# A hybrid Fourier and attention layer with 32 experts on one core: TensorE's work ahead of the first expert reordered, the first pick split, and the last gate and up unit loaded and multiplied by column halves

### Which function is being tuned?

```python
def rmsnorm(x, g, eps=NORM_EPS):
    return x * lax.rsqrt(jnp.mean(x * x, axis=-1, keepdims=True) + eps) * g

def fourier_mixer(u, w_mix):          # (1, 256, 512): 4 groups of 128 channels
    ug = u.reshape(b, s, FOURIER_GROUPS, FOURIER_CH)
    f = jnp.fft.fftn(ug, axes=(1, 3), norm="ortho").real
    return jnp.einsum("bsgc,gcd->bsgd", f, w_mix).reshape(b, s, FOURIER_WIDTH)

def windowed_gqa(q, k, v, sinks, rel_bias):   # 8 query heads, 2 kv heads of 64, window 128
    ...
    scores = jnp.where(valid, scores * HEAD_DIM ** -0.5 + bias, -1e30)
    m = jnp.maximum(jnp.max(scores, axis=-1, keepdims=True), sink)
    p = jnp.exp(scores - m)
    return (p / (jnp.sum(p, axis=-1, keepdims=True) + jnp.exp(sink - m))) @ v

def moe_ffn(h, ...):                  # 32 experts, the top 4 of each token, all in float32
    top_vals, top_idx = lax.top_k(h @ w_router + b_router, TOP_K)
    gates = jax.nn.softmax(top_vals, axis=-1)
    # for every chosen (token, expert):
    gu = xb @ w_gate_up[e] + b_gate_up[e]           # 1024 -> 2048
    g, up = jnp.minimum(gu[:, ::2], 7.0), jnp.clip(gu[:, 1::2], -7.0, 7.0)
    y = (g * jax.nn.sigmoid(g * 1.702) * (up + 1.0)) @ w_down[e] + b_down[e]
    ...

def reference(x, ...):                # x: (1, 256, 1024) float32
    z = rmsnorm(x, norm1) @ w_in                    # -> Fourier 512 | q 512 | k 128 | v 128
    mix = concat([rmsnorm(fourier_mixer(u, w_fourier), g_fourier_out),
                  rmsnorm(windowed_gqa(q, k, v, sinks, rel_bias), g_attn_out)])
    x = x + mix @ w_out
    return x + moe_ffn(rmsnorm(x, norm2), ...)
```

### Which lines change?

At the start, norm1 gets a semaphore of its own, and PE turns only norm1 into columns before x; the other norm vectors are turned behind the fifth block of the input projection. The gate and up biases are loaded later and turned into columns by PE between the transposes of tile 1 (ACT's copy of them moves with it). The transposes of the probabilities are split in two, with projection matmuls between the halves, the router of tile 0 comes ahead of the output projection of tile 1, and both first accumulator starts come ahead of the ranks of tile 1. The trip counts are computed ahead of the first rows. The first pick runs half of its columns, then the first gate and up unit, then the other half; the gate columns come behind all four units. The last expert's last gate and up unit is loaded as two column halves of 1 MB and multiplied half by half; the scatter of the expert before it moves from ahead of that unit into the middle of the last down projection.

```diff
...
     dn = [sb(f"dn{q}", [UNIT], F32, 128 + 16 * q) for q in range(DN_UNITS)]
-    b_gu_rows = sb("b_gu_rows", [DE], F32, 58.0625)
+    b_gu_rows = sb("b_gu_rows", [DE], F32, 161)
...
     ident_in = sem("ident_in")
-    const_in, rows_in, misc_in, bgu_in, wf_in = (sem(n) for n in ("const_in", "rows_in", "misc_in", "bgu_in", "wf_in"))
+    const_in, norm_in, rows_in, misc_in, bgu_in, wf_in, bdown_in = (sem(n) for n in ("const_in", "norm_in", "rows_in", "misc_in", "bgu_in", "wf_in", "bdown_in"))
     x_in = [sem(f"x_in{h}") for h in range(2)]
...
     hot_ready, scat_ps, scat_sb, pool_step, moe_step, scattered, pool_turn, last_rows = (sem(n) for n in ("hot_ready", "scat_ps", "scat_sb", "pool_step", "moe_step", "scattered", "pool_turn", "last_rows"))
+    last_gu_in = sem("last_gu_in")
     final_sb = [sem(f"final_sb{h}") for h in range(2)]
...
-    BOUND = (E // 2 - 1, E // 2 - 3, E - 1, E // 2)
-    MOST = (E * PASSES // 2 - 1, E * PASSES // 2 - 3, E * PASSES - 1, E * PASSES // 2)
+    BOUND = (E // 2 - 1, E // 2 - 2, E - 1, E // 2)
+    MOST = (E * PASSES // 2 - 1, E * PASSES // 2 - 2, E * PASSES - 1, E * PASSES // 2)
...
+    T_BANKS = ((2, 3), (0, 1))
...
             sp.dma_start(w_out_sb[i * HD:(i + 1) * HD, G:KD, :], rows.rearrange("(c d) n -> d c n", d=HD)).then_inc(wouta_in, 16)
-        sp.dma_start(b_gu_rows[0:2 * E, :], b_gate_up[0].rearrange("e (a n) -> (e a) n", a=2)).then_inc(bgu_in, 16)
         sp.dma_start(w_router_sb[:, :, :].rearrange("p (k r) n -> p k (r n)", r=2), w_router[0].rearrange("(k p r) n -> p k (r n)", p=P, r=2)).then_inc(late_in, 16)
...
             load_dn(sp, 0, u)
-        sp.wait_ge(s["bgu_ps"], 1)
         sp.wait_ge(s["score_sb"], 8)
...
         sp.wait_ge(s["four_ps"], 2)
-        sp.dma_start(b_down_sb[0:E, :], b_down[0]).then_inc(late_in, 16)
+        sp.dma_start(b_gu_rows[0:2 * E, :], b_gate_up[0].rearrange("e (a n) -> (e a) n", a=2)).then_inc(bgu_in, 16)
         sp.wait_ge(s["projf_ps"], 2 * NT)
...
         load_gu(sp, 1, GU_UNITS - 1, GU_RING - 1)
+        sp.wait_ge(s["bgu_ps"], 1)
+        sp.dma_start(b_down_sb[0:E, :], b_down[0]).then_inc(bdown_in, 16)
...
             next_gu(MIXED, p, range(2 - p, GU_UNITS))
-        with sp.Fori(MIXED + 1, last_pair) as g:
+        last_but_one = load_count(sp, 1)
+        with sp.Fori(MIXED + 1, last_but_one) as g:
             for p in range(2):
...
                 next_gu(g, p)
+        next_dn(last_but_one, 0)
+        next_gu(last_but_one, 0)
+        next_dn(last_but_one, 1)
+        next_gu(last_but_one, 1, range(GU_UNITS - 1))
...
+        sp.wait_ge(gu_used, 2 * GU_UNITS * last_but_one + 2 * GU_UNITS)
+        for a, done in enumerate((last_gu_in, gu_in[GU_RING - 1])):
+            sp.dma_start(gu[GU_RING - 1][:, :].rearrange("p (r n) -> p r n", r=2)[:, :, a * D:(a + 1) * D],
+                         w_gu_v[E - 1, GU_UNITS - 1].rearrange("p (r n) -> p r n", r=2)[:, :, a * D:(a + 1) * D]).then_inc(done, 16)
         for q in range(LAST_DN):
...
         rsqrt(rstdf, ssf, NT)
-        for n, (dst, src) in enumerate(((rstda, ssa), (rstd2, ss2))):
-            for t in range(NT):
-                pool.wait_ge(s["ss_ready"], 4 + 2 * n + t)
+        for t in range(NT):
+            for n, (dst, src) in enumerate(((rstda, ssa), (rstd2, ss2))):
+                pool.wait_ge(s["ss_ready"], 4 + 2 * t + n)
                 rsqrt(dst[:, t:t + 1], src[:, t:t + 1], 1)
...
         a.dma_start(ident, consts[:, 0:P]).then_inc(ident_in, 16)
-        for at, n, v in ((0, KD, norm1), (COL_F, G, g_fourier_out)):
-            a.dma_start(rows_sb[at:at + n, :], v.rearrange("l (a p) -> (l a) p", p=P)).then_inc(rows_in, 16)
+        a.dma_start(rows_sb[0:KD, :], norm1.rearrange("l (a p) -> (l a) p", p=P)).then_inc(norm_in, 16)
+        a.dma_start(rows_sb[COL_F:COL_A, :], g_fourier_out.rearrange("l (a p) -> (l a) p", p=P)).then_inc(rows_in, 16)
         a.dma_start(rows_sb[COL_A:COL_Q, :].rearrange("c (i d) -> c i d", i=HKV), g_attn_out[0].rearrange("(i c d) -> c i d", i=HKV, d=HD)).then_inc(rows_in, 16)
...
-        a.wait_ge(s["bgu_ps"], 1)
-        for j in range(2):
-            copy(b_gu[:, j, :].rearrange("p (c m) -> p m c", m=4),
-                 bank[0][:, 2 * P * j:2 * P * (j + 1)].rearrange("p (m c) -> p m c", m=4)).then_inc(s["bgu_sb"], 1)
...
         transposed_probs(1)
-        squares_a(1)
...
             a.wait_ge(s["x2t_ps"], 2 * t + b + 1)
-            copy(x2_t[:, 4 * b:4 * b + 4, t * P:(t + 1) * P], bank[2 * t + b][:, :].rearrange("p (k n) -> p k n", k=4)).then_inc(s["x2t_sb"], 1)
+            copy(x2_t[:, 4 * b:4 * b + 4, t * P:(t + 1) * P], bank[T_BANKS[t][b]][:, :].rearrange("p (k n) -> p k n", k=4)).then_inc(s["x2t_sb"], 1)
...
         transposed(0, 1)
+        squares_a(1)
         second_norm(0, (0, 1), ss2[:, 0:1])
...
         second_norm(1, (1,), ss2_half[:, 1:2])
+        a.wait_ge(s["bgu_ps"], 1)
+        for j in range(2):
+            copy(b_gu[:, j, :].rearrange("p (c m) -> p m c", m=4),
+                 bank[2][:, 2 * P * j:2 * P * (j + 1)].rearrange("p (m c) -> p m c", m=4)).then_inc(s["bgu_sb"], 1)
         exps_of_logits(1)
...
         v.wait_ge(s["pe_small"], 1)
-        step(nc.vector.tensor_copy(cols[:, :], bank[2][:, 0:NCOLS]))
+        step(nc.vector.tensor_copy(cols[:, 0:KD], bank[2][:, 0:KD]))
...
                 v.wait_ge(s["pe_small"], 2)
+                nc.vector.tensor_copy(cols[:, KD:NCOLS], bank[2][:, KD:NCOLS])
                 nc.vector.tensor_copy(ext_sb[0:HQ, :], bank[3][0:HQ, :]).then_inc(s["dve_small"], 1)
...
         nc.vector.tensor_scalar(iota1[:, :], c("iota")[:, 0:SLOTS], 1.0, None, ALU.add)
-        v.wait_ge(late_in, 16 * 2)
+        v.wait_ge(late_in, 16)
         nc.vector.tensor_tensor(w_router_sb[:, :, :], w_router_sb[:, :, :], cols[:, COL_2:NCOLS].unsqueeze(2).broadcast_to([P, KD, E]),
...
         fourier_rows(0)
+        fourier_rows(1)
         attended(0)
-        fourier_rows(1)
         attention_sum(0)
-        attended(1)
         attention_norm(0)
-        attention_sum(1)
-        attention_norm(1)
...
             for h in halves:
-                v.wait_ge(s["rstd_ready"], 4 + t)
+                v.wait_ge(s["rstd_ready"], 4 + 2 * t)
                 v.wait_ge(s["proj_ps"], 2 * t + h + 1)
...
-            v.wait_ge(s["rstd_ready"], 6 + t)
+            v.wait_ge(s["rstd_ready"], 5 + 2 * t)
             v.wait_ge(s["logit_ps"], t + 1)
-            step(nc.vector.scalar_tensor_tensor(out=lg[:, t, :], in0=bank[2 * t][:, 0:E], scalar=rstd2[:, t:t + 1], in1=b_router_sb,
+            step(nc.vector.scalar_tensor_tensor(out=lg[:, t, :], in0=bank[T_BANKS[t][0]][:, 0:E], scalar=rstd2[:, t:t + 1], in1=b_router_sb,
                                                 op0=ALU.mult, op1=ALU.add))
...
             v.wait_ge(s["sel_ready"], t + 1)
-            step(nc.vector.scalar_tensor_tensor(out=key[:, t, :], in0=bank[1][:, t * E:(t + 1) * E], scalar=1.0, in1=sel[:, t, :],
+            step(nc.vector.scalar_tensor_tensor(out=key[:, t, :], in0=bank[3][:, t * E:(t + 1) * E], scalar=1.0, in1=sel[:, t, :],
                                                 op0=ALU.add, op1=ALU.mult))
...
-        def rows(g, banks=(3, 0)):
...
-            for b in range(2):
+        def rows(g, banks=(3, 0), halves=range(2)):
...
+            for b in halves:
                 v.wait_ge(rows_ps, 2 * g + (b + 1))
...
         second_rows(0, (0, 1))
+        attended(1)
+        attention_sum(1)
         v.wait_ge(s["sq_done"], 5)
...
         choose(0)
-        second_rows(1, (0,))
-        weights(0)
+        attention_norm(1)
+        second_rows(1, (0, 1))
         places(0)
-        second_rows(1, (1,))
         v.wait_ge(s["x2t_ps"], 4)
-        nc.vector.tensor_copy(x2_t[:, 4:8, P:2 * P], bank[3][:, :].rearrange("p (k n) -> p k n", k=4)).then_inc(s["x2t_last"], 1)
+        nc.vector.tensor_copy(x2_t[:, 4:8, P:2 * P], bank[T_BANKS[1][1]][:, :].rearrange("p (k n) -> p k n", k=4)).then_inc(s["x2t_last"], 1)
         v.wait_ge(s["sq_done"], 7)
...
         v.wait_ge(s["total_ps"], 1)
-        nc.vector.tensor_reduce(n_max[0:1, 0:1], bank[2][0:1, 0:E], AX_X, ALU.max).then_inc(s["total_read"], 1)
-        weights(1)
...
+        step(nc.vector.tensor_reduce(n_max[0:1, 0:1], bank[2][0:1, 0:E], AX_X, ALU.max))
+        for b in range(1, PASSES):
+            ins = nc.vector.tensor_scalar(n_max[0:1, b:b + 1], n_max[0:1, 0:1], float(SLOTS * b), float(E // 2), ALU.is_gt, ALU.mult)
+        step(ins)
+        step(nc.vector.tensor_reduce(n_max[0:1, 0:1], n_max[0:1, 1:PASSES], AX_X, ALU.add))
+        for n, (per, add) in enumerate(((1, E // 2 - 1), (1, E // 2 - 2), (2, E - 1), (1, E // 2))):
+            ins = nc.vector.tensor_scalar(trips[0:1, n:n + 1], n_max[0:1, 0:1], float(per), float(add), ALU.mult, ALU.add)
+        ins.then_inc(s["trips_ready"], 1)
+        rows(0, (0, 3), range(1))
...
+        for t in range(NT):
+            weights(t)
         v.wait_ge(s["consts_made"], 1)
...
```

(124 more changed lines are left out.)

### What does the profiler show before the change?

How to read it: one execution, slowest core, us unless ns; L and a number is a source line. 1 busy time by engine, 2 the same in 40 slices (tenths; PEclk the granted TensorE clock), 3 DMA queues, 4 the chain that set the end, 5 groups by cost and what they waited for, 6 DMA issues and landing times.

```text
span 1033.2 us, 12250 instructions
## 1 busy us (share of the span) xinstructions
PE 979.9 (95%) x4607; PEld 416.5 (40%) x4607; DVE 205.9 (20%) x500; ACT 124.5 (12%) x268; POOL 100.5 (10%) x184
## 2 busy tenths in 40 slices
PE   7999999999989899898989899999999999898997
PEld 4764534343434334343434334343434343332432
DVE  1473412121212111121212101121212121110212
ACT  1052011111101101011101100101111101110111
POOL 0100101010101001010100101010101010010000
PEclk9999899999999999999999989999999999999999
DMA  8994599999999999999999999999999999999995
GB/s 327 277 413 173 190 429 428 428 427 428 429 429 429 428 428 429 428 428 428 429 429 429 428 429 427 422 426 430 429 429 426 428 429 431 427 428 429 428 429 237
DMA packets 34242, 417.79 MB, mean 404 GB/s; under 512 B 4412, under 2 KB 6092, under 8 KB 9396
## 3 DMA queue, kind: packets, MB, share of 16 engines
q1 hardware_dynamic: 34032, 417.52, 96.3%
q10 hardware_dynamic: 196, 0.08, 0.0%
HBM read 416.52 MB, written 1.06 MB: 404 GB/s over the span
## 4 chain that ended last, share of the span: by engine, by line
PE 64%; DMA 32%; DVE 1%; SPq 1%; issue 1%; ACT 0%; POOL 0%; ACTq 0%; DVEq 0%
PE bank L1116 23%; DMA gu<-in_w_gate_up_dram 18%; PE bank L1150 17%; DMA dn<-in_w_down_dram 14%; PE bank L1087 6%; PE bank L1128 4%; PE bank L982 3%; PE bank L1139 3%; PE bank L897 1%; PE bank L898 1%; PE bank L1161 1%; PE bank L920 1%; SPq L245 1%; DMA rows_sb<-in_norm_dram 0%; PE bank L1170 0%
## 5 line engine op out<-in xcount | busy, mean ns | idle before, releaser
L1116 PE MATMUL bank<-gu,xe 128*64 128x512 f32 x2048 | 448.8, 593 | 16.3 <-DMA gu<-in_w_gate_up_dram 16.3
L1116 PEld LDWEIGHTS bank<-gu,xe 128*64 128x64 f32 x2048 | 150.2, 137 | 309.2 <-issue 278.6
L1150 PE MATMUL bank<-dn,ae 128*64 128x512 f32 x992 | 232.8, 622 | 21.2 <-DMA dn<-in_w_down_dram 21.2
L799 DVE TENSOR_TENSOR guf<-bank,b_gu 128x512 f32<-128x512 f32 x64 | 44.0, 687 | 713.4 <-PE bank L1139 713.4
L1150 PEld LDWEIGHTS bank<-dn,ae 128*64 128x64 f32 x992 | 71.9, 143 | 160.4 <-issue 140.1
L423 ACT ACTIVATE gu_sb<-bank 128x512 f32<-128x512 f32 x64 | 38.2, 597 | 436.6 <-PE bank L1116 436.6
L379 POOL COPY pick_now<-picks 128x4 f32 (+2 forms) x47 | 9.1, 193 | 781.0 <-PE bank L1170 768.5
L1128 PE MATMUL bank<-y_sb,scatter 64*128 64x512 f32 x256 | 71.7, 639 | 0.7 <-ACT y_sb L423 0.7
L1087 PEld LDWEIGHTS bank<-hot,x_sb 128*128 128x128 f32 x512 | 63.3, 201 | 12.4 <-issue 12.4
L1087 PE MATMUL bank<-hot,x_sb 128*128 128x128 f32 x512 | 66.0, 289 | 0.0
L1139 PEld LDWEIGHTS bank<-const,gu_sb 128*128 128x128 f32 x256 | 35.7, 209 | 49.1 <-ACT gu_sb L423 25.6
(11 more groups left out here) (150 smaller groups left out, 326.1 us busy)
## 6 DMA issues: line engine op xcount, KB each, us to landing
gu<-in_w_gate_up_dram SPq DMA_DIRECT2D x128, 2048.0 KB, 27.8
dn<-in_w_down_dram SPq DMA_DIRECT2D x62, 2048.0 KB, 21.2
w_in_sb<-in_w_in_dram SPq DMA_DIRECT2D x8, 640.0 KB, 11.2
gu<-in_w_down_dram SPq DMA_DIRECT2D x4, 1024.0 KB, 34.6
w_out_sb<-in_w_out_dram SPq DMA_DIRECT2D x1, 2048.0 KB, 19.2
w_out_sb<-in_w_out_dram SPq DMA_DIRECT2D x2, 1024.0 KB, 14.7
toep<-bias_rows_dram SPq DMA_DIRECT2D x1, 1536.0 KB, 8.3
x_sb<-in_x_dram SPq DMA_DIRECT2D x4, 256.0 KB, 4.9
```

What stands on the lines that cost most here:

```text
L799: nc.vector.tensor_tensor(guf[:, :].rearrange("p (j c s) -> p j c s", j=2, c=4), T, bias, ALU.add).then_inc(turned_read, 1)
L1116: ins = mm(bank[n // 2][SLOTS * (n % 2):SLOTS * (n % 2 + 1), :].rearrange("q (m c) -> q m c", c=4), xe[:, 2 * k + r, p, :], by_part[:, r, ...
L1150: ins = mm(bank[3][SLOTS * n:SLOTS * (n + 1), :], ae[:, u, r % 2, r // 2, :], dn[u][:, r * D + n * HALF:r * D + (n + 1) * HALF], start=u = ...
```

### How long did it take before?

| what | us |
|---|---|
| time before, median of 3 runs (lowest to highest) | 1037.47 (1036.18 to 1039.09) |
| the profiled execution: its own time | 1035.27 |
| the profiled execution: its span | 1033.2 |
| PE busy; DVE; ACT; POOL | 979.9 (95%); 205.9; 124.5; 100.5 |
| bytes moved; mean rate; rate in most of the 40 slices | 417.79 MB; 404 GB/s; 427 to 430 GB/s |
| PE waits for down weights, in total; for gate and up weights | 21.2; 16.3 |
| last output projection matmuls of tile 1, begin and length | 103.26, 3.68 |
| one-hot matrix of tile 1 (second half), begin and length | 114.06, 0.54 |
| first pick, begin and length; the same work in the next pair | 116.31, 5.46; 163.41, 4.04 |
| first expert's gate and up matmuls (four units), begin and length | 121.91, 13.95 |
| last down projection, begin and length | 1019.02, 7.09 |

### What was expected?

Weight traffic was taken to bound the kernel, with the moment its stream restarts as the lever. 2.6 (start) + 3.2 (before the restart) - 0.6 (second slot) = 5.2 us gave 1032.3 us, range 1028.5 to 1036.

### Faster or slower?

| what | before | after |
|---|---|---|
| median time, 20 executions each | 1037.17 us | 1032.25 us |
| lowest to highest | 1031.3 to 1040.65 | 1028.14 to 1036.55 |
| profiled execution: span | 1033.2 us | 1029.7 us |
| restart of the weight stream (first reload that SP issues) | 125.78 | 120.90 |
| third gate and up unit of the last expert starts | 1006.71 | 1003.19 |

The account below looks back on a forecast made before the run.

Parts of the forecast that it names:

- the time is set at the restart and not by PE's total: Late in the kernel weight traffic bounds; the lever is the stream's restart, after PE uses the first unit at about 125.4 us.
- The start: Before the input projection: PE's 3.90 us wait for norm rows goes, later columns work remains, 2.6 us kept.
- The middle: Around the Fourier sums: no gain expected, a new gap eats the moved bias transposes and the filled gaps.
- a new gap of 2.7 us: At the Fourier sums: PE arrives after 7.0 us of projection, not 10.54, while DVE's sum ends only 1.1 us earlier.
- the way to a slower time: New gap drops PE's clock, projections and first unit lose 7 us, scatter costs 2: about 1041 us; chance of slower 0.05.
- From the end of the projections to the restart: Behind tile 1's output projection (ends 106.8): 3.2 us gained from accumulator starts, the split pick and the rows copy wait.
- accumulator starts that no longer delay the pick: Ahead of the first pick: one-hot matrices ready as before, accumulator starts no longer delay the pick, 1.5 us gained.
- the half of the pick that goes behind the first unit: At the first expert: half of the pick moves behind the first gate and up unit, 2.7 us gained.
- a wait on the copied rows: Between the first half of the pick and the first unit: waiting for the rows copy gives back 1.0 us.
- The stream behind the restart: After the first slot is freed: the second slot comes 0.6 us late for the stream, a loss.
- The end: Last expert: no gain; half of the last unit's 3.65 us overlaps, but the 1.99 us scatter lies inside the down projection.

### Why the time came out as predicted, and why not every step did

**The main cause.** The end of this kernel is the restart of its weight stream (the first reload that SP issues once PE has used a unit) plus a nearly fixed time: 906.7 to 909.9 us in the ten profiled executions that have no extra work in mid stream, whose restarts lie between 119.31 and 128.41 us. In the profiled pair the restart moved from 125.78 to 120.90 us and the span from 1033.2 to 1029.7 us. Ten extra matmuls in the changed kernel, about 8.7 us of PE work, cost 8.5 us where they stood ahead of the restart and 2.1 us in the middle of the stream. So the gain is not that PE is busy 975.2 us instead of 979.9. Both kernels use PE's early gate and up unit as the key that lets the transfers go on, and the change turns it earlier: in the profiled pair by 0.3 us up to the end of the output projection of tile 1 and by 4.6 us from there on. The prediction said that the time is set at the restart and not by PE's total, and this step held.

**The start: 2.6 us forecast, 2.1 us measured at the attention scores (53.44 to 51.37), more in effect.** PE waits 0.25 us instead of 3.90 us for the norm rows, then 1.58 us for the first block of w_in, which the prediction did not count. This part is necessary: with the wait for all norm rows put back, the changed kernel took 1036.09 us, ratio 0.9996 (0.9969 to 1.0023), and nothing of the gain could be measured. Its trace shows both halves of that: the projections of tile 1 end 3.7 us later than in the kernel before (110.45), and the 3.1 us won behind them (15.9 instead of 19.0) do not make up for it. And alone it did not measurably do it: put into the kernel before by itself it measured 0.999 (0.9963 to 1.0018). In its trace VectorE waited 4.4 us for the down biases' load, whose semaphore the router weights share, and the output projection of tile 1 ended at 108.03 us. With that load on a semaphore of its own as well, it ended at 105.17 us and the kernel took 1031.28 us, ratio 0.9963 (0.994 to 0.9987). The prediction did not name the moved load of the down biases at all, and on this evidence it is a part of the gain. It also took the wait of one trace for the wait: with the old start it was 3.90, 4.29 and 5.21 us in three profiled executions, so the start is worth more than 2.1 us in some.

**The middle: 0 forecast, 1.8 us lost.** The prediction saw that PE would reach the Fourier sums too early and charged a new gap of 2.7 us against the gaps that are filled. The size was right, 1.02 and 1.48 us in two waits. The step that failed is the clock behind them: it was left out of the sum and stood only in the way to a slower time. The trace shows that way on a small scale: PE waits 1.02 and 1.48 us, in the two-us stretches that follow the granted clock is 0.50 and 0.68 (0.50 is its level of 1.2 GHz), and one projection takes 5.29 instead of 3.60 us. So the end of tile 1's projections gains 0.3 us and not 2.1. Of the five profiled executions with these two waits, four show it (4.93 to 5.29 us) and one does not (3.60 us). With the third Fourier projection put back to fill the wait of 1.48 us, the changed kernel took 1029.61 us, ratio 0.9938 (0.9913 to 0.9962), and the stretch is 2.9 us shorter in its trace. By the trace that part of the change works against the rest; the interval still overlaps that of the change as it stands (0.9939 to 0.9972).

**From the end of the projections to the restart: 3.2 us forecast, 4.6 us measured (19.0 to 14.4).** The forecast added 1.5 us for accumulator starts that no longer delay the pick and 2.7 us for the half of the pick that goes behind the first unit, and took off 1.0 us for a wait on the copied rows. The terms were mis-sized, and the largest was not named. With only PE's two gaps of 0.98 and 0.88 us filled by throwaway matmuls in the old kernel, this stretch fell from 19.0 to 16.0 us, and its first pick from 5.46 to 3.92 us: 3.0 of the 4.6 us are the clock in this pair, which fell to 0.50 before and stayed at 1.00 after. Over all profiled executions: the four of the old order with both gaps have the low clock there and 17.6 to 19.1 us. Of the six of the new order, two have it as well, over the accumulator starts, and then lose 1.4 to 1.6 us (15.9 us instead of 14.4). In the changed kernel, splitting the pick is worth 1.0 us of this stretch (it is 15.5 us with the pick in one piece), where the forecast booked 1.7, as it halved a pick of 5.46 us that ran at the low clock. What is left, 0.5 us, is mostly the gate columns (0.31 us from 121.60 to 121.91), which no longer stand ahead of the first unit.

**The stream behind the restart: 0.6 us lost by forecast, 1.4 us in the profiled pair (880.9 to 882.3 us from the restart to the third unit of the last expert).** The forecast let the second slot come 0.6 us late. By the rates up to 144 us the changed kernel has moved 1.76 MB more than the kernel before, 4.1 us of the stream, so about 0.8 of the 4.9 us are lost at once, to the second slot that comes free behind the other half of the pick. With the whole first pick put back ahead of the first unit that time is 880.2 us, and the median (1031.86 us) no worse: the split earns nothing that can be measured. The other 0.6 us are below what the rates resolve, and a second profile of the kernel before differs by 0.4 us from the first.

**The end: 0 forecast, 0 measured.** It is 26.5 us from the third unit of the last expert to the end in both. The down projection begins 5.6 us earlier, 2.1 us more than the unit before it, and the scatter of 1.99 us inside it takes that back. No run put the old end back into the changed kernel, so this rests on the two traces.

So the forecast of 1032.3 us met 1032.25 us partly by luck. Of the 5.2 us forecast, 0.5, 1.8 and 0.8 us did not come and 1.4 us came on top, which leaves the 3.5 us of the profiled pair. The medians differ by 4.9 us. Two things that one pair does not show can make that up, and no run divides it between them. The wait for the norm rows that the change takes away was longer in other executions (up to 5.21 us). And PE's clock is low in fewer executions: 5 of 20 with a mean under 0.985, against 50 of 81. At a mean clock of 0.985 or more the medians of these differ by 0.9 us only (1032.7 to 1031.8), below it by 4.7 us (1038.9 to 1034.2). But that split is fragile: among executions of 0.985 or more, the kernel before with norm1 and the down biases on semaphores of their own took 1030.0 us, and the kernel before beside it 1034.5. That fewer falls of the clock bring a part of the gain is supported by the kernel before with its two gaps filled: 11 of 12 executions under 1037 us, against 12 of 23 beside it. Its ratio, 0.9984 (0.9962 to 1.0006), does not settle how much.

The Trainium skill, "TensorE: Matmul & The Clock Gate", Part 1 on the clock gate, says that the clock has two levels, follows how busy PE has recently been, and that the number of matmuls run at the low one at the start of a kernel differs between executions of the same kernel. By that rule filled gaps should narrow the spread, and here they did: 1032.7 to 1037.9 us in 12 executions, a standard deviation of 1.3 us, against 1031.0 to 1040.0 us in the 23 of the kernel before in the same session, 3.0 us.

### What carries over to other kernels?

Where a stream of loads stands until a first consumer frees a slot, find that one event, and value a change by what it does to it; work moved out from ahead of it counts, the same work later hardly does. Before PE's work is moved, look for what it will wait for instead, and charge the low clock for the wait as well: here a gap of 1.5 us cost another 1.3 to 1.7 us behind it in four of five executions. A difference of 1 us between two profiled executions says little by itself; look for it in several. A semaphore shared by two loads makes the early one as late as the late one, and it hides until something else gets faster.

### What did the runs show of the hardware that was not expected?

PE's clock fell to 1.2 GHz behind gaps of only about 1 us: two of 0.98 and 0.88 us among transposes and 32-column matmuls in the kernel before (in all four profiled executions of that order), and 1.02 and 1.48 us on either side of 7.1 us of full-width matmuls in the changed one (in four of five). One such gap does not always do it: with the third projection put back, the wait of 1.02 us stands alone and the granted clock stays at 1.00 from 64 to 76 us.

Nor is a gap needed. With the wait for all norm rows put back into the changed kernel, PE has no wait from 101.5 us until behind the fall, runs 4.2 us of ranks, transposes and 32-column matmuls from 110.45 us, and the granted clock is 0.72 in 114 to 116 us and 0.50 in 116 to 118 us. The run with extra work in mid stream shows the same (0.56 in 110 to 112 us). What sets the moment of a fall stays open.

The kernel before shows its fall again in a second profiled execution, at the same place but shorter (0.58, 0.57, then 1.00 in three two-us stretches), and its first pick takes 4.25 us there instead of 5.46, so the same instructions differ by a microsecond or more from one execution to the next.
